# Scan chunks of a bidirectional SSD mixer: three elementwise steps and two sums move from VectorE to GpSimd, one scaling moves from ScalarE to VectorE

## The chip, the cores and the metric

The kernel runs on one core of one Trainium2 chip. The metric is the device time of one execution in microseconds (us), as the median of three runs. A profile of one execution shows for each engine when it worked: TensorE (PE, with its weight loads as PEld), VectorE (DVE), ScalarE (ACT), GpSimd (POOL), and the queue engine SyncE (SP).

## The reference, cut to what matters

Two layers (`DEPTH` = 2) run over 1024 tokens of width 1024 in float32. Each layer has a mixing half and a convolutional FFN half. The mixing half holds dilated attention, a gated MLP (gMLP), and the mixer that the change touches, a Mamba-2 scan in both directions. It has 8 heads of 64 (512 columns), 2 groups, a state of 128, and it works in 8 chunks of 128 tokens:

```
decay_in = exp(where(tri, seg, -inf))              # per head, 128 x 128
y_diag   = einsum(cb, decay_in, xdt)               # inside a chunk
states   = einsum(bc, decay_out, xdt)              # what a chunk adds to the state
h_next   = h * chunk_decay + states                # the scan over chunks
y_off    = einsum(cc, h_prev, exp(acs))            # what earlier chunks give a chunk
y        = y_fwd + y_bwd + d_skip * xs
y        = rmsnorm(y * silu(z)) * out_gain
```

The scan runs once forward and once backward, and `y` takes the outputs of both.

## The kernel before, in words

Every engine has its own instruction stream, written out by hand, and the streams meet at semaphores only. A layer does its input projection, attention (interleaved with the last projection units), the backward state recurrence (chunks 7 to 1, which leaves the backward states in `BW`), then the forward scan over chunks `c` = 0 to 7, then the output projection and the FFN. The change is in the forward scan, and all of it runs twice, once a layer.

For a chunk `c` after the first, TensorE does in this order: the off-diagonal outputs from the forward state `CURF` and the backward state `BW` into PSUM banks 5 and 6 (L895, four matmuls, signals `yo_full`); two sums of the decay exponents (L873, L878); the gMLP mixing (L903, L906, signals `mx_full`); the transposes of the next chunk's input and its B·C products (L862, L865); the new state from the weighted x `XW` into bank 7 (L918, `sf_full`); two more exponent sums for the next chunk; and the diagonal outputs from the masked decays `SEG` into bank 4, in two halves of eight matmuls, one for each group (L930, `yd_full`). The off-diagonal outputs of chunk `c+1` come next and wait for `curf_ready` of chunk `c`.

ScalarE copies the chunk's x (`XS`, L1346) and B·C (`BC`, L1350) out of PSUM, takes the exponentials into `SEG` (L1358, 16 small instructions), scales the backward output from bank 6 into `Y2` (L1368, eight instructions, one for each head) and takes the sums of squares of the chunk before (L1328).

VectorE does, for a middle chunk: `XW` = `XS` · weights (L1853); `CURF` · chunk decay (L1856); `Y1` = bank 5 · decay (L1858); the gMLP gate (L1864); `Y3` = `XS` · `d_skip` (L1865); twice, for each group, the sum of the two directions' decays in `SEG` (L1847) and its product with `BC` (L1848); `CURF` + bank 7 (L1872); `Y1` + `Y3` (L1878); `Y1` + `Y2` (L1881); `Y1` + bank 4 (L1887); and the product with the silu gate `ZG` into `YT` (L1889). The last chunk has no `XW`, no state and no `Y2`, the first no forward state. `step.then(...)` makes the engine wait for the end of the instruction that it just issued.

GpSimd splits the streamed weights only: a loop over 96 units, each in two halves, which takes the high part of a 128x1024 block (L495) and the rest (L497) into one of two slots. A unit waits for its block (`raw_full`) and for a free slot (`w_used`). SyncE's queue brings the next raw block when a half is split (`w_ready`).

Buffers `Y1`, `Y2`, `Y3`, `CURF`, `XW`, `SEG`, `BC`, `XS`, `ZG` and `YT` all lie in SBUF, `bank(n)` in PSUM.

Of the kernel before, what the change touches and what calls it, by code (L numbers as in the profile page):

```python
# [19 lines left out]
F32 = mybir.dt.float32  # L20
F32R = mybir.dt.float32r
ALU = mybir.AluOpType
ACT = mybir.ActivationFunctionType
# [3 lines left out]
DEPTH, SEQ, DM = 2, 1024, 1024  # L27
# [23 lines left out]
NBUCK = 32  # L51
STEPS = NT * AH_
LINKS = NT - 1
G_FIRST = 2 * KT
G_HEAVY = (6, 11, 16, 21, 25, 30)
G_STEP = [10, 12, 10, 10] + [9 if j in G_HEAVY else 7 if j < G_HEAVY[0] else 6 for j in range(4, STEPS)]
# [87 lines left out]
def trunk(nc, xT, xtok, wst, params, consts, onehot, lnrow, table, outT):  # L144
# [10 lines left out]
    with ExitStack() as ctx:  # L155
# [134 lines left out]
        def sem(name):  # L290
            return ctx.enter_context(nc.semaphore(name))
# [32 lines left out]
        t_full, bst_ready, xs_ready = sem("t_full"), sem("bst_ready"), sem("xs_ready")  # L324
        ab_full, curf_ready, y12_done, gt_done = sem("ab_full"), sem("curf_ready"), sem("y12_done"), sem("gt_done")
        far_ready, ldt_ready = sem("far_ready"), sem("ldt_ready")
        exp_ready, w_masked, yo_full, sf_full = sem("exp_ready"), sem("w_masked"), sem("yo_full"), sem("sf_full")
        xw_ready, yd_full, yz_ready, yss_ready = sem("xw_ready"), sem("yd_full"), sem("yz_ready"), sem("yss_ready")
        vn_ready, mx_full, chunk_done, chunk_step = sem("vn_ready"), sem("mx_full"), sem("chunk_done"), sem("chunk_step")
# [17 lines left out]
        def settle(eng):  # L347


            eng.sem_inc(settled, 1)  # L350
# [19 lines left out]
        def per_head(t, w=HD):  # L370

            return t.unsqueeze(2).to_broadcast((P, t.shape[1], w))
# [107 lines left out]
        @block.gpsimd  # L480
        def _(pool):
            pool.sem_inc(w_ready, 2)

            with pool.Fori(0, DEPTH * UNITS // SLOTS) as r:
                for s in range(SLOTS):
                    for hf in range(2):
                        n = (r * SLOTS + s) * 2 + hf
                        pool.wait_ge(raw_full[hf], 16 * (r * SLOTS + s + 1))
                        if hf == 0:
                            pool.wait_ge(w_used, r * SLOTS + s + 1)  # L490
                        hi, lo = (t[:, W_AT[s] + hf * 4 * W_PITCH[s]:W_AT[s] + (hf + 1) * 4 * W_PITCH[s]]
                                  .rearrange("p (k n) -> p k n", k=4)[:, :, 0:UC] for t in (WH, WL))
                        raw = RAW[:, hf, :].rearrange("p (k n) -> p k n", k=4)
                        settle(pool)
                        nc.gpsimd.tensor_copy(hi, raw).then_inc(hi_done, 1)  # L495
                        pool.wait_ge(hi_done, n + 1)
                        nc.gpsimd.tensor_tensor(lo, raw, hi.bitcast(F32), ALU.subtract).then_inc(w_ready, 1)  # L497


        @block.tensor  # L500
# [519 lines left out]
        def _(act):  # L1020
# [115 lines left out]
            for l in range(DEPTH):  # L1136
# [205 lines left out]
                for c in range(NT):  # L1342
                    n, par = l * NT + c, c % 2
                    act.wait_ge(t_full, n + 1)
                    act.wait_ge(yz_ready, n + 1)
                    A(XS[:, par], bank(0), ACT.Copy).then_inc(xs_ready, 1)  # L1346
                    act.wait_ge(w_masked, 2 + n * 2)
                    if c:
                        act.wait_ge(sf_full, l * LINKS + c)
                    A(BC[:].rearrange("p a g n -> p (a g n)"), bank(1), ACT.Copy).then_inc(bst_ready, 1)  # L1350
                    for j in range(4):
                        g, d = divmod(j, 2)
                        act.wait_ge(ab_full, 1 + n * 4 + j + 1)
                        if j == 0:
                            act.wait_ge(yd_full, n + 1)
                        for h in range(4):
                            e = d * 8 + g * 4 + h
                            last = A(SEG[par][:, j, h, :], PS[:, 2 + j % 2, h * P:(h + 1) * P], ACT.Exp,  # L1358
                                     bias=NACS[:, c, e:e + 1])
                        last.then_inc(exp_ready, 1)  # L1360
                        if j == 1:
                            v_scaled(c)
                    if c < LINKS:
                        act.wait_ge(yo_full, n + 1)
                        act.wait_ge(chunk_done, 1 + n)
                        for h in range(HEADS):
                            cols = slice(h * HD, (h + 1) * HD)
                            last = A(Y2[:, cols], PS[:, 6, cols], ACT.Copy, scale=EACS[:, c, 8 + h:9 + h])  # L1368
                        last.then_inc(y2_ready, 1)
                    if c:  # L1370
                        square_sums(c - 1)

# [57 lines left out]
        def _(dve):  # L1430
# [141 lines left out]
            for l in range(DEPTH):  # L1572
# [251 lines left out]
                yss = Steps(dve, yr_step, 2)  # L1824
                yss.begin(l)
                dve.wait_ge(vr_ready, l + 1)
                step = Steps(dve, chunk_step, 6 * NT - 4)
                step.begin(l)
                for i2 in range(NT // 2):
                    for par in range(2):  # L1830
                        c = i2 * 2 + par
                        n, k = l * NT + c, l * LINKS + c

                        def heads(t, lo):

                            return t[:, c, lo:lo + 8].unsqueeze(2).to_broadcast((P, HEADS, HD))

                        def by_head(t):
                            return t.rearrange("p (h e) -> p h e", h=HEADS)


                        def masked():

                            dve.wait_ge(bst_ready, n + 1)
                            for g in range(GROUPS):
                                dve.wait_ge(exp_ready, 2 + n * 4 + 2 * g + 2)
                                step.then(TT(SEG[par][:, 2 * g], SEG[par][:, 2 * g], SEG[par][:, 2 * g + 1], ALU.add))  # L1847
                                TT(SEG[par][:, 2 * g], SEG[par][:, 2 * g], BC[:, 1, g, :].unsqueeze(1).to_broadcast((P, 4, P)),  # L1848
                                   ALU.mult).then_inc(w_masked, 1)

                        dve.wait_ge(xs_ready, n + 1)
                        if c < LINKS:
                            TT(by_head(XW[:]), by_head(XS[:, par]), heads(WST, 0), ALU.mult).then_inc(xw_ready, 1)  # L1853
                        dve.wait_ge(yo_full, n + 1)
                        if 0 < c < LINKS:
                            step.then(TT(by_head(CURF[:]), by_head(CURF[:]), heads(CDEC, 0), ALU.mult))  # L1856
                        if c:
                            TT(by_head(Y1[:]), by_head(bank(5)), heads(EACS, 0), ALU.mult).then_inc(y12_done, 1)  # L1858
                        if c == LINKS:
                            masked()  # L1860
                            y_inverse(0, NT - 1)
                        dve.wait_ge(mx_full, n + 1)
                        dve.wait_ge(zg_full[par], 16 * (l * (NT // 2) + i2 + 1))
                        TT(YT[:, c, INNER:INNER + GW], PS[:, 7, 0:GW], ZG[:, par, 2, :], ALU.mult).then_inc(gt_done, 1)  # L1864
                        step.then(TT(by_head((Y3 if c else Y1)[:]), by_head(XS[:, par]), per_head(par_("d_skip")), ALU.mult))  # L1865
                        if c < LINKS:
                            masked()

                        if c < LINKS:
                            dve.wait_ge(sf_full, k + 1)  # L1870
                            if c:
                                ins = TT(CURF[:], CURF[:], bank(7), ALU.add)  # L1872
                            else:
                                ins = nc.vector.tensor_copy(CURF[:], bank(7))
                            ins.then_inc(curf_ready, 1)
                        if c:
                            dve.wait_ge(y12_done, 1 + k)
                            step.then(TT(Y1[:], Y1[:], Y3[:], ALU.add))  # L1878
                        if c < LINKS:
                            dve.wait_ge(y2_ready, k + 1)  # L1880
                            step.then(TT(Y1[:], Y1[:], Y2[:], ALU.add))  # L1881

                        if c == LINKS:
                            normalise(0)
                            normalise(1)
                        dve.wait_ge(yd_full, 2 + n + 1)
                        TT(Y1[:], Y1[:], bank(4), ALU.add).then_inc(chunk_done, 1)  # L1887
                        dve.wait_ge(chunk_done, 1 + n + 1)
                        TT(YT[:, c, 0:INNER], Y1[:],  # L1889
                           ZG[:, par, 0:2, :].rearrange("p a b -> p (a b)"), ALU.mult).then_inc(yz_ready, 1)  # L1890
                        dve.wait_ge(yz_ready, 2 + n + 1)
                        dve.sem_inc(zg_used, 1)
# [206 lines left out]
```

## Time and profile before

| | us |
|---|---|
| time, median of three runs | 2614.61 |
| lowest and highest | 2613.61, 2614.97 |
| span of the profiled execution | 2612.3 |
| TensorE busy in it | 2557.5 (98%) |
| VectorE busy | 1431.4 (55%) |
| ScalarE busy | 893.8 (34%) |
| GpSimd busy | 726.6 (28%) |

The span runs from the first to the last instruction of the profiled execution. No device time is listed for that one execution apart from its span, which is 2.3 us under the median of the runs. The busy shares are means over the whole span; the scan over chunks is a small part of it, in which the engines' shares are others.

A timeline row reads: start, duration, engine, line, operation, output<-inputs, shape of output<-input, and count; a bracket names an idle time and what ended it. A row of a table by stretches reads: stretch, its length, and for each engine the busy time in it and the number of instructions; then the granted TensorE clock (1.00 is the 2.4 GHz level, 0.50 the 1.2 GHz level), the DMA share and GB/s.

### The profile page before, as it was taken

What the parts mean: (1) busy time and instruction counts of PE and PEld (TensorE: products, weight loads), DVE (VectorE), ACT (ScalarE), POOL (GpSimd) and SP (SyncE); (2) the same over time, 40 slices, a digit from 0 to 9 for tenths busy, and PEclk for the clock granted to TensorE, in tenths of its full rate; (3) what the DMA queues carried; (4) which work ended last, traced back from release to release, by engine and by line L of the source; (5) the groups of instructions that cost most, each with busy time, mean ns of one, the idle gap of its engine ahead of it and who ended that gap; (6) DMA issues with size and microseconds to landing.
All of it is one profiled execution on the core that took longest, in us unless ns stands there. A gap on an engine that the chain in (4) does not pass through costs nothing.

```text
span 2612.3 us, 33401 instructions
## 1 busy us (share of the span) xinstructions
PE 2557.5 (98%) x13362; PEld 2164.1 (83%) x13362; DVE 1431.4 (55%) x1687; ACT 893.8 (34%) x1540; POOL 726.6 (28%) x388
## 2 busy tenths in 40 slices
PE   7999999999999999999999999999999999999999
PEld 6989997788888888888788899887888888888887
DVE  3476559645444444444666755694564444444445
ACT  4335658413111222222234365683232222222221
POOL 3232110033333333333323311101333333333331
PEclk9999999999999999999999999998999999999999
DMA  4433443211111111111123344522111111111112
GB/s 152 129 121 122 150 135 131 77 49 49 49 49 49 49 49 49 49 49 49 62 97 97 97 145 146 161 91 76 54 49 49 49 49 49 49 45 45 48 48 74
DMA packets 72043, 204.64 MB, mean 78 GB/s; under 512 B 5816, under 2 KB 28344, under 8 KB 70456
## 3 DMA queue, kind: packets, MB, share of 16 engines
q1 hardware_dynamic: 51848, 178.13, 20.7%
q10 hardware_dynamic: 20056, 24.51, 3.1%
q8 instruction: 106, 1.74, 0.3%
q14 instruction: 33, 0.27, 0.0%
HBM read 175.32 MB, written 27.30 MB: 78 GB/s over the span
## 4 chain that ended last, share of the span: by engine, by line
PE 85%; DVE 8%; ACT 3%; issue 2%; DMA 1%; SPq 0%; ACTq 0%; DVEq 0%
PE PS L505 23%; PE PS L509 23%; PE PS L508 23%; PE PS L589 3%; PE PS L593 3%; PE PS L592 3%; PE PS L759 2%; PE PS L748 2%; DVE SEG L1847 1%; PE PS L738 1%; ACT LG L1246 1%; PE PS L737 1%; DVE CV L1644 1%; ACT PTX L1253 1%; DMA XTOK<-xtok 1%
## 5 line engine op out<-in xcount | busy, mean ns | idle before, releaser
L505 PE MATMUL PS<-HH,WH 128*128 128x512 f32 x1904 | 747.7, 393 | 0.0
L495 POOL CAST WH<-RAW 128x1024 fp32r<-128x1024 f32 x192 | 237.2, 1236 | 1828.9 <-PE PS L505 1368.2
L508 PE MATMUL PS<-HL,WH 128*128 128x512 f32 x1904 | 744.6, 391 | 0.0
L509 PE MATMUL PS<-HH,WL 128*128 128x512 f32 x1904 | 744.5, 391 | 0.0
L497 POOL TENSOR_TENSOR WL<-RAW,WH 128x1024 fp32r<-128x1024 f32 x192 | 494.6, 2576 | 15.4
L1915 DVE TENSOR_TENSOR X<-PS,X 128x512 f32<-128x512 f32 x384 | 259.0, 689 | 374.6 <-PE PS L509 374.3
L509 PEld LDWEIGHTS PS<-HH,WL 128*128 128x128 f32 x1904 | 357.4, 188 | 79.9
L505 PEld LDWEIGHTS PS<-HH,WH 128*128 128x128 f32 x1904 | 357.8, 188 | 77.9
L508 PEld LDWEIGHTS PS<-HL,WH 128*128 128x128 f32 x1904 | 357.7, 188 | 77.2
L1399 ACT ACTIVATE FPAD<-PS 128x512 f32<-128x512 f32 x176 | 102.5, 595 | 884.6 <-PE PS L509 884.6
L1933 DVE SCALAR_TENSOR_TENSOR CVV<-FPAD,PARM,CVV 128x1024 f32<-128x1024 f32 x44 | 95.3, 2165 | 377.8 <-ACT CVV L1405 377.8
L505 PE MATMUL PS<-AHI,WH 128*128 128x512 f32 x704 | 277.6, 394 | 1.3 <-DVE X L1915 1.3
L509 PE MATMUL PS<-AHI,WL 128*128 128x512 f32 x704 | 277.2, 394 | 0.0
L508 PE MATMUL PS<-ALO,WH 128*128 128x512 f32 x704 | 276.7, 393 | 0.0
L589 PE MATMUL PS<-WH,HH 128*128 128x256 f32 (+1 forms) x896 | 261.3, 292 | 4.6 <-DVE HL L1460 4.2
L593 PE MATMUL PS<-WH,HL 128*128 128x256 f32 (+1 forms) x896 | 254.0, 284 | 0.0
L592 PE MATMUL PS<-WL,HH 128*128 128x256 f32 (+1 forms) x896 | 253.9, 283 | 0.0
L589 PEld LDWEIGHTS PS<-WH,HH 128*128 128x128 f32 x896 | 171.2, 191 | 7.5 <-issue 4.0
L592 PEld LDWEIGHTS PS<-WL,HH 128*128 128x128 f32 x896 | 171.1, 191 | 0.1
L593 PEld LDWEIGHTS PS<-WH,HL 128*128 128x128 f32 x896 | 170.8, 191 | 0.0
L505 PEld LDWEIGHTS PS<-AHI,WH 128*128 128x128 f32 x704 | 132.3, 188 | 32.4 <-DVE X L1915 2.2
L509 PEld LDWEIGHTS PS<-AHI,WL 128*128 128x128 f32 x704 | 132.1, 188 | 31.1
(227 smaller groups left out, 3052.3 us busy)
## 6 DMA issues: line engine op xcount, KB each, us to landing
RAW<-wst SPq DMA_DIRECT2D x192, 512.0 KB, 3.5
TOE<-toe_d SPq DMA_DIRECT2D x64, 512.0 KB, 3.8
XBS<-xbc_d SPq DMA_DIRECT2D x24, 512.0 KB, 4.3
xbc_d<-CV ACTq DMA_DIRECT2D x16, 512.0 KB, 3.8
tok_d<-ST ACTq DMA_DIRECT2D x12, 512.0 KB, 3.5
ZG<-tok_d SPq DMA_DIRECT2D x16, 384.0 KB, 3.6
toe_d<-row_d SPq DMA_DIRECT2D x4, 1024.0 KB, 12.9
X<-xT SPq DMA_DIRECT2D x2, 2048.0 KB, 7.9
```

Source lines behind the costliest of these rows:

```text
L495: nc.gpsimd.tensor_copy(hi, raw).then_inc(hi_done, 1)
L497: nc.gpsimd.tensor_tensor(lo, raw, hi.bitcast(F32), ALU.subtract).then_inc(w_ready, 1)
L505: ins = nc.tensor.matmul(out, wh, xh, start=first, stop=False)
L508: nc.tensor.matmul(out, wh, xl, start=False, stop=False)
L509: return nc.tensor.matmul(out, wl, xh, start=False, stop=last)
L589: ins = nc.tensor.matmul(o, xh, wh, start=(k == 0), stop=False)
L592: nc.tensor.matmul(o, xh, wl, start=False, stop=False)
L593: return nc.tensor.matmul(o, xl, wh, start=False, stop=(k == KT - 1))
L748: last = nc.tensor.transpose(PS[:, 4 + t // 4, (t % 4) * P:(t % 4 + 1) * P], LG[:, j % 2, t * P:(t + 1) * P], ident)
L1399: A(FPAD[:, x % 2, 1 + th * HALF:1 + (th + 1) * HALF], bank(f % 4), ACT.Copy).then_inc(a_free, 1)
L1915: TT(x, bank(4 + i % 4), x, ALU.add).then_inc(b_free, 1)
L1933: step.then(STT(t, FPAD[:, x % 2, 0:SEQ], PARM[:, at:at + 1], t, ALU.mult, ALU.add))
```

## The change

In the scan, GpSimd takes over five instructions of a middle chunk: `XW` = `XS` · weights, `CURF` · chunk decay, `Y3` = `XS` · `d_skip`, `Y3` + `Y2` and `Y3` + `Y1`. VectorE loses these five and takes over the scaling of the backward output, `Y2` = bank 6 · decay, as one instruction, and ScalarE loses its eight. New semaphores are `y3_ready` (the sum is complete), `cd_ready` (the state is decayed) and `p_step` (GpSimd waits for its own instruction). GpSimd's loop over weight units is cut at the unit `IN_U + 1` of each layer, and the scan stands between that unit's split and the next one's. The first chunk has three of the five GpSimd instructions (`XW`, `Y3`, `+Y2`), the last one two (`Y3`, `+Y1`).

```diff
@@ gpsimd
+            def scan(l):
+                step = Steps(pool, p_step, SUM_STEPS)
+                step.begin(l)
+                for c in range(NT):
+                    n, xs = l * NT + c, by_head(XS[:, c % 2])
+                    pool.wait_ge(xs_ready, n + 1)
+                    if c < LINKS:
+                        if c:
+                            pool.wait_ge(sf_full, l * LINKS + c)
+                        nc.gpsimd.tensor_tensor(by_head(XW[:]), xs, per_head(WST[:, c, 0:8]), ALU.mult).then_inc(xw_ready, 1)
+                    if 0 < c < LINKS:
+                        pool.wait_ge(yo_full, n + 1)
+                        nc.gpsimd.tensor_tensor(by_head(CURF[:]), by_head(CURF[:]), per_head(CDEC[:, c, 0:8]), ALU.mult
+                                                ).then_inc(cd_ready, 1)
+                    pool.wait_ge(chunk_done, 1 + n)
+                    step.then(nc.gpsimd.tensor_tensor(by_head(Y3[:]), xs, per_head(par_("d_skip")), ALU.mult))
+                    if c < LINKS:
+                        pool.wait_ge(y2_ready, l * LINKS + c + 1)
+                        ins = nc.gpsimd.tensor_tensor(Y3[:], Y3[:], Y2[:], ALU.add)
+                        if c:
+                            step.then(ins)
+                    if c:
+                        pool.wait_ge(y12_done, 1 + l * LINKS + c)
+                        ins = nc.gpsimd.tensor_tensor(Y3[:], Y3[:], Y1[:], ALU.add)
+                    ins.then_inc(y3_ready, 1)
+                step.end()
+            for l in range(DEPTH):
+                u0 = l * UNITS
+                split_pairs(u0, u0 + IN_U + 1)
+                split(u0 + IN_U + 1, 0)
+                scan(l)
+                split(u0 + IN_U + 2, 1)
+                split_pairs(u0 + IN_U + 3, u0 + UNITS)
@@ scalar
-                    if c < LINKS:
-                        act.wait_ge(yo_full, n + 1)
-                        act.wait_ge(chunk_done, 1 + n)
-                        for h in range(HEADS):
-                            cols = slice(h * HD, (h + 1) * HD)
-                            last = A(Y2[:, cols], PS[:, 6, cols], ACT.Copy, scale=EACS[:, c, 8 + h:9 + h])
-                        last.then_inc(y2_ready, 1)
@@ vector
-                        dve.wait_ge(xs_ready, n + 1)
+                        dve.wait_ge(yo_full, n + 1)
                         if c < LINKS:
-                            TT(by_head(XW[:]), by_head(XS[:, par]), heads(WST, 0), ALU.mult).then_inc(xw_ready, 1)
-                        dve.wait_ge(yo_full, n + 1)
-                        if 0 < c < LINKS:
-                            step.then(TT(by_head(CURF[:]), by_head(CURF[:]), heads(CDEC, 0), ALU.mult))
+                            TT(by_head(Y2[:]), by_head(bank(6)), heads(EACS, 8), ALU.mult).then_inc(y2_ready, 1)
...
-                        step.then(TT(by_head((Y3 if c else Y1)[:]), by_head(XS[:, par]), per_head(par_("d_skip")), ALU.mult))
...
                             if c:
+                                dve.wait_ge(cd_ready, l * (LINKS - 1) + c)
                                 ins = TT(CURF[:], CURF[:], bank(7), ALU.add)
...
-                        if c:
-                            dve.wait_ge(y12_done, 1 + k)
-                            step.then(TT(Y1[:], Y1[:], Y3[:], ALU.add))
-                        if c < LINKS:
-                            dve.wait_ge(y2_ready, k + 1)
-                            step.then(TT(Y1[:], Y1[:], Y2[:], ALU.add))
...
                         dve.wait_ge(yd_full, 2 + n + 1)
-                        TT(Y1[:], Y1[:], bank(4), ALU.add).then_inc(chunk_done, 1)
+                        dve.wait_ge(y3_ready, n + 1)
+                        TT(Y1[:], Y3[:], bank(4), ALU.add).then_inc(chunk_done, 1)
```

## Rows read from the trace of the kernel before

**Rows 1.** Busy time by engine in one middle chunk, 433.31 to 442.56 us.

```profile
433.31:442.56 9.25, 9.02 (x57) 7.75 (x57) 8.86 (x15) 8.14 (x32) 0.00 (x0) 1.00 0.29 101
```

**Rows 2.** Timeline of VectorE over one middle chunk.

```profile
435.88 0.69 DVE L1853 TENSOR_TENSOR XW<-XS,WST 128x512 f32<-128x512 f32 x1
436.49 0.68 DVE L1856 TENSOR_TENSOR CURF<-CURF,CDEC 128x512 f32<-128x512 f32 x1
437.21 0.69 DVE L1858 TENSOR_TENSOR Y<-PS,EACS 128x512 f32<-128x512 f32 x1
437.82 0.41 DVE L1864 TENSOR_TENSOR YT<-PS,ZG 128x256 f32<-128x256 f32 x1
438.15 0.68 DVE L1865 TENSOR_TENSOR Y<-XS,PARM 128x512 f32<-128x512 f32 x1
438.87 0.69 DVE L1847 TENSOR_TENSOR SEG<-SEG 128x512 f32<-128x512 f32 x1
439.59 0.69 DVE L1848 TENSOR_TENSOR SEG<-SEG,BC 128x512 f32<-128x512 f32 x1
440.20 0.68 DVE L1847 TENSOR_TENSOR SEG<-SEG 128x512 f32<-128x512 f32 x1
440.92 0.69 DVE L1848 TENSOR_TENSOR SEG<-SEG,BC 128x512 f32<-128x512 f32 x1
441.53 0.68 DVE L1872 TENSOR_TENSOR CURF<-CURF,PS 128x512 f32<-128x512 f32 x1
...
445.13 0.69 DVE L1853 TENSOR_TENSOR XW<-XS,WST 128x512 f32<-128x512 f32 x1
```

**Rows 3.** Timeline of TensorE over one middle chunk.

```profile
433.36 1.08 PE L895 MATMUL PS<-CURF,XBS 128*128 128x256 f32 x4
434.28 1.03 PE L895 MATMUL PS<-BW,XBS 128*128 128x256 f32 x4
434.96 0.58 PE L873 MATMUL PS<-FAR,IDR 128*128 128x512 f32 x1
...
436.06 1.00 PE L903 MATMUL PS<-ST,PARM 128*128 128x64 f32 x8
436.87 0.36 PE L906 MATMUL PS<-GRP,BST 68*128 68x256 f32 x1
...
438.38 1.10 PE L918 MATMUL PS<-XW,BC 128*128 128x256 f32 x4
439.13 0.58 PE L873 MATMUL PS<-FAR,IDR 128*128 128x512 f32 x1
...
441.67 1.10 PE L930 MATMUL PS<-XS,SEG 128*128 128x64 f32 x8 [0.16 <-DVE SEG L1848]
442.61 1.08 PE L895 MATMUL PS<-CURF,XBS 128*128 128x256 f32 x4
```

**Rows 4.** Timeline of VectorE and GpSimd at the second layer's first norm.

```profile
1318.66 0.68 DVE L1440 TENSOR_TENSOR ACC<-ACC,SQ 128x512 f32<-128x512 f32 x1
...
1319.92 0.87 DVE L1460 TENSOR_TENSOR HL<-HF,HH 128x512 fp32r<-128x512 f32 x1
...
1320.32 2.70 POOL L497 TENSOR_TENSOR WL<-RAW,WH 128x1024 fp32r<-128x1024 f32 x1
1320.71 2.86 DVE L1440 TENSOR_TENSOR ACC<-ACC,SQ 128x512 f32<-128x512 f32 x1
```

**Rows 5.** Timeline of VectorE and GpSimd in the first layer's FFN.

```profile
651.87 2.41 POOL L497 TENSOR_TENSOR WL<-RAW,WH 128x1024 fp32r<-128x1024 f32 x1
653.12 0.69 DVE L1915 TENSOR_TENSOR X<-PS,X 128x512 f32<-128x512 f32 x1 [0.67 <-PE PS L509]
```

**Rows 6.** Busy time and granted clock about the first layer's last chunk.

```profile
474.00:476.00 2.00, 0.55 (x5) 0.58 (x6) 1.93 (x4) 1.98 (x7) 0.00 (x0) 1.00 0.00 0
...
478.00:480.00 2.00, 1.38 (x7) 0.98 (x7) 1.97 (x5) 0.00 (x0) 0.00 (x0) 0.50 0.00 0
```

**Rows 7.** Timeline of TensorE in the second layer's last chunk.

```profile
1767.02 3.20 PE L930 MATMUL PS<-XS,SEG 128*128 128x64 f32 x16 [1.27 <-DVE SEG L1848]
```

More of the change, by code:

```diff
@@ L53 @@
 LINKS = NT - 1
+SUM_STEPS = NT + LINKS - 1
 G_FIRST = 2 * KT
@@ L326, in trunk @@
         far_ready, ldt_ready = sem("far_ready"), sem("ldt_ready")
+        y3_ready, p_step, cd_ready = sem("y3_ready"), sem("p_step"), sem("cd_ready")
         exp_ready, w_masked, yo_full, sf_full = sem("exp_ready"), sem("w_masked"), sem("yo_full"), sem("sf_full")
@@ L482, in _, with split @@
             pool.sem_inc(w_ready, 2)
[L484 to L497, printed above, removed]
+            def split(u, s):
+                for hf in range(2):
+                    n = u * 2 + hf
+                    pool.wait_ge(raw_full[hf], 16 * (u + 1))
+                    if hf == 0:
+                        pool.wait_ge(w_used, u + 1)
+                    hi, lo = (t[:, W_AT[s] + hf * 4 * W_PITCH[s]:W_AT[s] + (hf + 1) * 4 * W_PITCH[s]]
+                              .rearrange("p (k n) -> p k n", k=4)[:, :, 0:UC] for t in (WH, WL))
+                    raw = RAW[:, hf, :].rearrange("p (k n) -> p k n", k=4)
+                    settle(pool)
+                    nc.gpsimd.tensor_copy(hi, raw).then_inc(hi_done, 1)
+                    pool.wait_ge(hi_done, n + 1)
+                    nc.gpsimd.tensor_tensor(lo, raw, hi.bitcast(F32), ALU.subtract).then_inc(w_ready, 1)
@@ new lines, in split_pairs, with by_head @@
+            def split_pairs(first, end):
+                with pool.Fori(first // SLOTS, end // SLOTS) as r:
+                    for s in range(SLOTS):
+                        split(r * SLOTS + s, s)
+            def by_head(t):
+                return t.rearrange("p (h e) -> p h e", h=HEADS)
+            def scan(l):
[24 more added lines that the diff above has]
+                step.end()
@@ L1826, in _ @@
                 dve.wait_ge(vr_ready, l + 1)
-                step = Steps(dve, chunk_step, 6 * NT - 4)
+                step = Steps(dve, chunk_step, 2 * NT)
                 step.begin(l)
```

## The prediction, made before the changed kernel ran

> **What bounds the kernel now.** The busy shares come first: TensorE works through 98% of the span, so only a stretch in which it waits, or in which its order is held by another engine, can give anything back. The scan over chunks is such a stretch. The table by stretches gives one middle chunk [rows 1]: 9.25 us, TensorE 9.02, VectorE 8.86, ScalarE 8.14, GpSimd nothing, clock 1.00. Two engines look full there, and the reader is to see which one really is. The timeline of VectorE [rows 2] shows starts that follow one another at 0.61 us (next instruction independent) or 0.72 us (it waits for the one before), 0.33 after the 256-wide gate, with no wait for another engine anywhere, and the next chunk's L1853 starts 9.25 us after this one's. So VectorE sets the period. TensorE [rows 3] waits for it: the second half of the diagonal outputs (L930) stood idle for L1848. Without such waits its order would take 1.60 for the off-diagonal outputs, 1.10 for four exponent matmuls, 2.32 to the state matmuls, 0.75 for these, at most 1.10 for the next four exponent matmuls, and twice 0.94 for the diagonal halves: 8.75 us. So the floor is 0.50 us under today's period, however much VectorE is relieved.
>
> **The change, part by part.** *VectorE loses* XW (0.61), the decay of the state (0.72), d_skip (0.72) and two sums; five instructions from L1872 to the next chunk take 3.60, so 0.72 each, 1.44. It gains Y2 at 0.61, like L1858, which has the same kind of operands. New sum 9.25 - 3.49 + 0.61 = 6.37 us. That alone would leave TensorE's 8.75 as the bound.
>
> *ScalarE loses* eight scalings. It stays below the others at 8.14 busy and less, so that is worth nothing.
>
> *GpSimd gains* five instructions of 128x512 with two SBUF inputs. No row shows that width. The 128x1024 subtraction takes 2.41 us undisturbed [rows 5]. Half of that is 1.20 if nothing in it is fixed, 2.41 if all is; I take 1.37 (below). Five are about 6.9 us, under 8.75: by its own work GpSimd would not be the bound. Its weight splits neither hide nor cost anything: it has no work in the chunks [rows 1].
>
> *What the instructions cost each other* is the point on which the sum turns. On the rows of the second layer's norm [rows 4], L1440, which reads two SBUF tiles, takes 0.68 us alone. Issued at 1320.71 while GpSimd's subtraction was in flight, it took 2.86. The GpSimd instruction, issued at 1320.32 while L1460 (again two SBUF tiles) ran until 1320.79, took 2.70 instead of 2.41. So they don't share: the later one stands until the earlier one lets go, and each gets its turn between two of the other's. L1440 ends at 1323.57, so it began in earnest at 1322.89: the GpSimd instruction held what they share for 1322.89 - 1320.79 = 2.10 us of its length, leaving 0.31 outside. At half the width I take a hold of 1.05 and a length of 1.05 + 0.31 = 1.37. The hold is at least 1.05 and at most 2.10; VectorE's 0.41 for 256 columns and 0.69 for 512 [rows 2] leave a fixed part of 0.13 only, which speaks for the lower end. L1915, which reads PSUM and one SBUF tile, took its usual 0.69 inside such a subtraction, and the subtraction took 2.41 [rows 5]. So only VectorE's instructions with two SBUF inputs collide. In the changed chunk these are the four on SEG (L1847, L1848, twice) and the gate L1889. Y2, Y1, the gMLP gate, the state sum and the sum with bank 4 read PSUM and pass freely.
>
> The Trainium skill (SBUF — State Buffer, "Who interferes with whom") says that the second of such a pair blocks fully for the whole instruction of the first. By that rule the time would be that of the whole-length rival below; the trace agrees that the second blocks, but shows 2.10 us of 2.41 held.
>
> **A middle chunk laid out.** Zero is the end of the off-diagonal outputs (435.31 in [rows 3]). GpSimd starts the state's decay at 0.06 and d_skip at 1.4, which lets go at about 2.62. VectorE does Y2 and Y1 by 1.28, waits for the gMLP product, which ends 437.23 - 435.31 = 1.92, and issues the first SEG instruction at 0.06 + 0.33 later, 2.31. Then they alternate, since each is queued before the other ends: SEG sum 2.62 to 3.31, GpSimd +Y2 to 4.36, SEG product to 5.05, +Y1 to 6.10, SEG sum to 6.79, the next chunk's XW to 7.84, SEG product to 8.53. Undisturbed the four would end at 2.31 + 0.72 + 0.61 + 0.72 + 0.69 = 5.05. They end 3.48 us late. Queued behind them: the second diagonal half, 0.06 + 0.94, then the off-diagonal outputs and all up to the gMLP product, 437.23 - 433.36 = 3.87, which starts the next round. Cycle undisturbed: 0.06 + 0.33 + 2.74 + 0.06 + 0.94 + 3.87 = 8.00, hidden under TensorE's 8.75. With the collisions: 8.00 + 3.48 = 11.48, and this is the new bound, 2.23 over 9.25. L1889 meets no GpSimd work: by then XW is done and the next decay waits for the next off-diagonal outputs. The sum with bank 4 waits for the diagonal outputs, not for GpSimd, whose last sum ended at 6.1; the state sum ends at 9.1, before TensorE is ready for it.
>
> *Sum.* Chunks 1 to 5: 5 x 2.23 = 11.2. Chunk 6 lacks the next XW among its four: 2.23 - 1.05 = 1.2. In the last chunk the two GpSimd instructions that collide cost about what VectorE's two lost ones (1.44) save, and the first chunk has no period to lengthen: 0. Per layer 12.4, both layers 24.8; I take 24.
>
> *The clock.* TensorE would idle after the first diagonal half for over 2 us in every middle chunk. The one place in the scan where it idles long now is the last chunk: busy for 0.55 of 2 us, and 2 us on the granted clock is 0.50 [rows 6]; in the second layer L930 follows an idle 1.27 us, and its 16 matmuls then take 3.20 instead of twice 1.10 [rows 3, 7]. On the cycle lie 0.94 + 3.87 = 4.8 us of TensorE's work. Between no fall and a fall in all six middle chunks, at 1.45 times, the cost is 0 to 6 x 2.2 = 13 us per layer. The idle time per chunk is longer than the one that went before a fall, but the chunk around it is fuller; I take somewhat under half, 5 per layer, 10 in all.
>
> Forecast: 2614.6 + 24 + 10 = 2648.6, say 2648 us, slower. The span of the profiled execution, 2612.3, lies 2.3 under the median of the runs; the increments are put on the median.
>
> **The rivals.** *The collision does not bite* (other side: faster). If GpSimd's instructions fall outside VectorE's four, or the pair passes at this width and with these strided operands, TensorE's floor decides: 0.50 x 6 plus 1.44 in the last chunk, 4.4 per layer, 2606 us. Against it stands that three of five GpSimd instructions become ready exactly while SEG is being done, and that [rows 4] show the block at VectorE's very width. It decides if the four SEG instructions together are delayed by less than 0.75 us (8.75 - 8.00); one collision is enough to spoil it. Chance 0.10.
>
> *Only two collide in each chunk.* The next XW slips behind the last SEG product if GpSimd starts it 0.5 us later than laid out. Then 1.18 x 6 = 7 per layer, 2629 us. For it: GpSimd's pace between dependent instructions is not shown at this width. Chance 0.12.
>
> *The collisions as laid out, the clock holds:* 2638 us. For it: rows of middle chunks have the clock at 1.00. Chance 0.22.
>
> *GpSimd holds for its whole 1.37 us.* Each wait on +Y2, +Y1 and XW grows by 0.32 and that on d_skip by 0.13: 1.1 us more in each of five chunks, 0.8 in chunk 6, 12.6 in both layers, 2661 us. The rows speak against it with 2.10 of 2.41. Chance 0.06. (It is what the Trainium skill says in SBUF — State Buffer, "Who interferes with whom".)
>
> *The clock falls in every middle chunk:* 13 per layer in place of 5, 2664 us and more if the stretches at 0.50 take in other work. Chance 0.06, above the range for the most part.
>
> *The gains and collisions cancel* (about one collision per chunk): 2614 to 2620. Chance 0.04. A change without effect can be ruled out, since VectorE has no slack in the chunk and loses 2.9 us of work.
>
> **How the numbers follow.** The forecast has 0.40 as the likeliest case, its own range 2640 to 2657. About 0.2%, 5 us, is what can be told from no change here. Slower: 0.40 + 0.12 + 0.22 + 0.06 + 0.06 = 0.86; same 0.04; faster 0.10. The range runs from the two-collision case with a little room, 2622, to a little over the whole-length case, 2666, and leaves out the faster case, the cancelled one and most of the one with the clock down in every chunk: 0.10 + 0.04 + 0.06 = 0.20.
>
> **What would show it right or wrong.** Right: the period of a middle chunk at 11 to 12 us; L1847 and L1848 at their new lines lasting about 1.7 us instead of 0.69 in alternation with GpSimd instructions that last up to 2 us, while Y2, Y1 and the PSUM sums keep 0.69; TensorE idle over 2 us ahead of the second diagonal half, released by the SEG product; stretches of granted clock 0.50 inside the scan. Wrong: SEG at 0.69 beside GpSimd at work, and a period of 8.75; or a GpSimd instruction well off 1.37 us; or the sum with bank 4 waiting for GpSimd, which would make GpSimd's own chain the bound.

## The result, and the profile after

The changed kernel takes 2636.41 us (median of four runs, 2633.14 to 2638.55) against 2614.11 for the kernel before beside it: 1.0086 times as long, 95% interval 1.0074 to 1.0099. It is slower by 22.3 us, where 34 (24 + 10) were forecast. The profiled execution is the longest of the four, 2638.55 us with a span of 2636.8, against a span of 2612.3 before. The first part of its page:

```profile
PE 2565.3 (97%) x13362; PEld 2172.5 (82%) x13362; DVE 1429.2 (54%) x1631; ACT 871.6 (33%) x1428; POOL 816.8 (31%) x458
```

VectorE is busy longer than the work it was left with would need, as its lengths below show. **Where the 24.5 us of the two spans lie** was read from the starts of the same instructions in both traces. The scans, from the first chunk's output gate to the last's, took 64.5 us in each layer before; now they take 82.8 and 73.8, so 18.3 + 9.3 = 27.6 us more. Both layers' attention and FFN agree to 0.1 us. The start of the run is 2.4 us shorter now, and the stretches about the scans differ by +0.8 and -2.3, +0.6 and 0.2 us; such pieces differ by as much between profiles of one kernel.

The table of busy time by stretches shows a middle chunk of the second layer and one of the first; it answers to [rows 1], with the same columns.

```profile
1736.29:1747.13 10.84, 8.81 (x57) 7.68 (x56) 9.12 (x10) 6.50 (x25) 6.38 (x5) 1.00 0.26 85
439.36:452.73 13.37, 11.93 (x57) 10.16 (x56) 8.51 (x10) 6.45 (x24) 6.38 (x5) 0.76 0.22 70
```

VectorE has ten instructions instead of 15 and is busy 9.12 us instead of 8.86. GpSimd has its five. The period is 10.84 us at full clock, and 13.37 in a chunk whose mean clock is 0.76. The timeline of the first of these, with VectorE, GpSimd and the diagonal and off-diagonal products of TensorE, answers to [rows 2, 3].

```profile
1737.36 0.69 DVE L1893 TENSOR_TENSOR Y<-PS,EACS 128x512 f32<-128x512 f32 x1 [0.37 <-PE PS L942]
1737.40 1.04 POOL L523 TENSOR_TENSOR CURF<-CURF,CDEC 128x512 f32<-128x512 f32 x1 [4.30 <-PE PS L942]
1738.40 1.04 POOL L526 TENSOR_TENSOR Y<-XS,PARM 128x512 f32<-128x512 f32 x1
1739.28 0.42 DVE L1901 TENSOR_TENSOR YT<-PS,ZG 128x256 f32<-128x256 f32 x1 [0.64 <-PE PS L953]
1739.52 1.27 POOL L529 TENSOR_TENSOR Y<-Y,Y 128x512 f32<-128x512 f32 x1
1739.62 1.72 DVE L1887 TENSOR_TENSOR SEG<-SEG 128x512 f32<-128x512 f32 x1
1740.87 1.61 POOL L534 TENSOR_TENSOR Y<-Y,Y 128x512 f32<-128x512 f32 x1
1741.38 1.66 DVE L1888 TENSOR_TENSOR SEG<-SEG,BC 128x512 f32<-128x512 f32 x1
1742.45 1.49 POOL L520 TENSOR_TENSOR XW<-XS,WST 128x512 f32<-128x512 f32 x1
1742.96 1.53 DVE L1887 TENSOR_TENSOR SEG<-SEG 128x512 f32<-128x512 f32 x1
1743.18 1.08 PE L977 MATMUL PS<-XS,SEG 128*128 128x64 f32 x8 [1.02 <-DVE SEG L1888]
1744.52 0.69 DVE L1888 TENSOR_TENSOR SEG<-SEG,BC 128x512 f32<-128x512 f32 x1
1745.13 0.68 DVE L1909 TENSOR_TENSOR CURF<-CURF,PS 128x512 f32<-128x512 f32 x1
1745.27 1.10 PE L977 MATMUL PS<-XS,SEG 128*128 128x64 f32 x8 [1.01 <-DVE SEG L1888]
1746.21 1.08 PE L942 MATMUL PS<-CURF,XBS 128*128 128x256 f32 x4
1746.41 0.69 DVE L1918 TENSOR_TENSOR Y<-Y,PS 128x512 f32<-128x512 f32 x1 [0.60 <-PE PS L977]
1747.13 0.69 DVE L1920 TENSOR_TENSOR YT<-Y,ZG 128x512 f32<-128x512 f32 x1
```

Follow the middle lines in order of start. GpSimd and VectorE take turns: +Y2 (L529), SEG sum (L1887), +Y1 (L534), SEG product (L1888), XW (L520), SEG sum. VectorE's three take 1.72, 1.66 and 1.53 us instead of 0.69, so 1.03 + 0.97 + 0.84 = 2.84 us late. The fourth, 1744.52, has GpSimd done ahead of it and takes 0.69. VectorE's instructions with a PSUM operand take 0.69 or less throughout, Y2 (L1893) beside the running decay too. TensorE stands 1.02 us before the first diagonal half and 1.01 before the second, both released by a SEG product.

How long each GpSimd instruction holds follows from VectorE's true start, 0.69 before its end. +Y2 lets go at 1741.34 - 0.69 = 1740.65, 0.14 before its own end. +Y1 holds from 1741.34 to 1742.35, 1.01 us, and ends 0.13 later. XW holds from 1743.04 to 1743.80, 0.76 us, and ends 0.14 later. The other way round, +Y1 ends 1.14 us after the SEG sum that held it up (1742.48 against 1741.34), though such a sum takes 1.27 by itself. So what was held up has about 0.13 us less to do once it is released. Whether the first one lets go early, or the first part of the held-up one passes beforehand, no run separates; what a meeting costs is the same in both readings.

The clock answers to [rows 6]. Three stretches of the first layer, by the same table:

```profile
433.00:436.00 3.00, 2.12 (x13) 1.48 (x11) 2.97 (x3) 0.03 (x1) 2.31 (x2) 1.00 0.00 0
436.00:439.00 3.00, 2.36 (x10) 2.28 (x11) 1.54 (x3) 2.39 (x9) 0.00 (x0) 0.59 0.00 0
439.00:442.00 3.00, 3.00 (x9) 2.37 (x8) 1.02 (x2) 0.67 (x3) 0.00 (x0) 0.50 0.27 74
```

TensorE was idle for 0.88 of the 3 us ahead of the fall, and the granted clock then is 0.50, the 1.2 GHz level. The chain of waits (start, length, what) shows what that costs; its first two lines are the first chunk's, without the fall:

```profile
412.37 1.10 PE PS L977 x8
413.47 1.78 PE PS L942 x8
...
434.41 1.46 DVE SEG L1887
436.64 1.97 PE PS L977 x8
438.60 3.52 PE PS L942 x8
443.66 0.84 PE PS L950 x8
```

The later lines are the chunk with the fall: the second diagonal half takes 1.97 instead of 1.10, the off-diagonal outputs 3.52 instead of 1.78, together 2.6 us; by the gMLP product (L950) the clock is back, 0.84. The period of such a chunk was 13.37, so 2.53 over 10.84.

### The profile page after: what moved, and what is told of

Read it like the earlier page. It is cut to its first block, busy times and chain, and to the rows that moved or that the text cites. A ratio compares the mean times of both kernels' runs of the same rounds, so it can differ in the third digit from the quotient of the medians.

```text
span 2636.8 us, 33232 instructions
## 1 busy us (share of the span) xinstructions
PE 2565.3 (97%) x13362; PEld 2172.5 (82%) x13362; DVE 1429.2 (54%) x1631; ACT 871.6 (33%) x1428; POOL 816.8 (31%) x458
## 4 chain that ended last, share of the span: by engine, by line
PE 87%; DVE 7%; ACT 3%; issue 2%; DMA 1%; SPq 0%; ACTq 0%; DVEq 0%
PE PS L552 23%; PE PS L556 22%; PE PS L555 22%; PE PS L636 3%; PE PS L640 3%; PE PS L639 3%; PE PS L806 2%; PE PS L795 2%; DVE SEG L1887 2%; DVE SEG L1888 1%; PE PS L942 1%; PE PS L977 1%; PE PS L785 1%; ACT LG L1293 1%; PE PS L784 1%
```

## The experiments

The table gives the periods of the chunks in us, from one output gate to the next, in each profile's first layer (chunks 1 to 5, then 6, then the last), and the two scans' lengths.

| kernel | chunks 1 to 5 | 6 | last | scans |
|---|---|---|---|---|
| before | 9.41 9.25 9.24 9.25 9.25 | 9.24 | 8.90 | 64.5, 64.5 |
| changed | 11.70 13.43 13.37 13.12 11.96 | 11.18 | 8.08 | 82.8, 73.8 |
| changed, second profile | 11.70 13.45 13.31 11.76 12.24 | 9.99 | 8.08 | 80.5, 73.8 |
| XW late | 9.98 11.67 9.99 9.99 10.58 | 11.06 | 8.37 | 71.6, 69.7 |
| XW and sums late | 9.65 8.80 8.81 8.80 8.81 | 8.81 | 7.69 | 61.4, 61.4 |
| narrow GpSimd | 8.36 8.35 8.33 8.34 8.35 | 8.34 | 7.55 | 57.6, 57.6 |
| sums back on VectorE | 9.07 8.43 8.44 9.20 9.14 | 8.56 | 7.77 | 60.6, 60.6 |
| two steps only | 8.72 8.59 8.41 8.41 8.41 | 8.41 | 8.17 | 59.1, 58.8 |
| four matmuls between | 10.83 10.84 10.84 10.84 10.83 | 10.56 | 8.09 | 72.8, 72.8 |

In the changed kernel's second layer four of the five were 10.83 or 10.84 and one 12.20.

**XW waits until VectorE's four SEG instructions are done.** One collision is taken away by making GpSimd late; its wait is the edit.

```diff
                         if c:
                             pool.wait_ge(sf_full, l * LINKS + c)
+                            pool.wait_ge(w_masked, 2 + n * 2)
                         nc.gpsimd.tensor_tensor(by_head(XW[:]), ...
```

> The changed kernel, with one wait more: GpSimd starts the next chunk's XW only when VectorE's four SEG instructions are done. One of three collisions goes. Theory: the second SEG sum falls from 1.52 to 0.69 us, the period at the full clock from 10.84 to about 10.0, 0.83 x 5 in each layer, 8 us, and with TensorE's idle time shorter by as much some of the half clock goes too: 2624 us (2618 to 2630). Rival (GpSimd's own lateness sets the period, so anything later on GpSimd costs): XW comes later, TensorE's state matmuls wait for it, 2636 us or more.

Measured: 2620.39 us (2618.55 to 2623.86), ratio 1.0030, interval 1.0017 to 1.0042. The timeline of a middle chunk (SEG sum L1888, SEG product L1889, XW L521):

```profile
1713.35 1.73 DVE L1888 TENSOR_TENSOR SEG<-SEG 128x512 f32<-128x512 f32 x1
1715.11 1.66 DVE L1889 TENSOR_TENSOR SEG<-SEG,BC 128x512 f32<-128x512 f32 x1
1716.69 0.68 DVE L1888 TENSOR_TENSOR SEG<-SEG 128x512 f32<-128x512 f32 x1
1717.40 0.69 DVE L1889 TENSOR_TENSOR SEG<-SEG,BC 128x512 f32<-128x512 f32 x1
...
1718.26 1.04 POOL L521 TENSOR_TENSOR XW<-XS,WST 128x512 f32<-128x512 f32 x1 [2.04 <-DVE SEG L1889]
```

The third SEG instruction is back at 0.68, the other two are as they were, and the undisturbed period is 9.99: 8.00 + 1.03 + 0.97 = 10.00. So the period follows the collisions one by one, and the undisturbed cycle of the prediction, 8.00, has the right size. Chunk 6 of the changed kernel, which has no next XW, shows the same: 9.99 in the second layer. The longer periods of this run are chunks with a lower clock, 0.89 in the one of 11.67.

**The sums wait as well**, so that none of the three meets SEG:

```diff
+                            pool.wait_ge(w_masked, 2 + n * 2)
                         nc.gpsimd.tensor_tensor(by_head(XW[:]), ...
...
+                    pool.wait_ge(w_masked, 2 + n * 2 + 2)
                     if c < LINKS:
                         pool.wait_ge(y2_ready, l * LINKS + c + 1)
```

> The changed kernel, with two waits more: GpSimd starts +Y2, +Y1 and the next chunk's XW only when VectorE's four SEG instructions of the chunk are done. No collision with SEG is left. Theory: SEG at 0.69 us throughout, the cycle through SEG falls to 8.0 to 8.6 us, TensorE's own order (8.75 us at most) is the bound, granted clock 1.00, and the time is 2602 to 2612 us, faster than the kernel before. Rival (GpSimd's lateness): the sum with bank 4 waits for GpSimd by over 1 us, Y2 and Y1 of the next chunk come late, periods of 10 us and more, 2625 us and up.

Measured: 2599.57 us (2599.01 to 2605.30), ratio 0.9956, interval 0.9942 to 0.9970: faster than the kernel before, and just under the expected 2602 to 2612. Its timeline (SEG sum L1889, +Y2 L531, +Y1 L536, sum with bank 4 L1920):

```profile
1721.07 0.69 DVE L1889 TENSOR_TENSOR SEG<-SEG 128x512 f32<-128x512 f32 x1
...
1722.62 1.27 POOL L531 TENSOR_TENSOR Y<-Y,Y 128x512 f32<-128x512 f32 x1 [2.74 <-DVE SEG L1890]
1723.97 1.27 POOL L536 TENSOR_TENSOR Y<-Y,Y 128x512 f32<-128x512 f32 x1
...
1725.34 0.69 DVE L1920 TENSOR_TENSOR Y<-Y,PS 128x512 f32<-128x512 f32 x1 [2.25 <-POOL Y L536]
```

All collisions on SEG are gone, with the same work on the same engines. The bound is now a chain through GpSimd's sums, not TensorE's order as expected: VectorE waits 2.25 us for +Y1, at 8.81 us per chunk. The clock did not fall in chunks 1 to 6 of either scan; in the last chunk it did, as in the kernel before (a mean of 0.72 against 0.80 in the first layer).

**GpSimd's instructions cut to eight columns** in chunks 1 to 7, which leaves most of the arithmetic of the five steps out; `cut` takes the first of each head's 64 columns:

```diff
-                    n, xs = l * NT + c, by_head(XS[:, c % 2])
+                    n, xs = l * NT + c, by_head(XS[:, c % 2])[:, :, 0:1 if c else HD]
...
-                        ins = nc.gpsimd.tensor_tensor(Y3[:], Y3[:], Y2[:], ALU.add)
+                        ins = nc.gpsimd.tensor_tensor(cut(Y3), cut(Y3), cut(Y2), ALU.add)
```

> The changed kernel, with GpSimd's instructions in chunks 1 to 7 cut to one column of each head's 64 (8 columns of 512); the other columns keep what the buffers held, so that this leaves out most of that arithmetic. All waits and instructions stay. Theory: without long holds SEG is at 0.7 to 0.9 us, the period is TensorE's floor, 8.6 to 8.8 us, the clock stays at 1.00, 2602 to 2608 us. Rival (semaphores and issue on GpSimd, not the length of its instructions, set the period): over 2620 us.

Measured: 2599.75 us (2595.55 to 2600.44), ratio 0.9948, interval 0.9931 to 0.9964. The stretch of one middle chunk:

```profile
1721.40:1729.75 8.35, 8.35 (x57) 7.68 (x56) 6.28 (x10) 6.54 (x25) 1.15 (x5) 1.00 0.31 110
```

TensorE is busy all of it, VectorE 6.28, and GpSimd's five take 1.15 us together. With GpSimd's cost all but gone the change would gain, and TensorE's own order needs 8.35 us, not 8.75 or the expected 8.6 to 8.8; so the time lies under the expected 2602 to 2608.

**Y2 alone moved to VectorE**, on the kernel before, with all else left as it was there:

```diff
+                        if c < LINKS:
+                            TT(by_head(Y2[:]), by_head(bank(6)), heads(EACS, 8), ALU.mult).then_inc(y2_ready, 1)
```

> The kernel before, with the scaling of the backward output alone moved from ScalarE to VectorE. Theory (VectorE sets the period before, ScalarE is off the path): the period goes from 9.25 by one start-to-start of 0.61 to 9.86 us, 0.61 x 7 x 2 = 8.5 us: 2622 us (2619 to 2626). Rival (ScalarE's eight scalings held the chunk up): 2614 us or less.

Measured: 2618.54 us (2615.63 to 2621.55), ratio 1.0020, interval 1.0011 to 1.0030; the stretch of one middle chunk:

```profile
1732.03:1741.87 9.84, 9.03 (x58) 7.74 (x56) 9.46 (x15) 6.52 (x25) 0.00 (x0) 1.00 0.27 95
```

One instruction of 0.61 us more makes the period 9.25 + 0.59. VectorE did set the period before, and relieving ScalarE (8.14 to 6.52 busy) gives nothing. The time lies just under the expected 2619 to 2626: a scan is longer by 3.1 us (67.6 against 64.5), not by 0.61 x 7 = 4.3, as its last chunk is shorter (8.55 against 8.90).

**Decay and d_skip alone on GpSimd**, on the kernel before: XW, the sums and Y2 stay where they were. The GpSimd part that remains:

```diff
+                    if 0 < c < LINKS:
+                        pool.wait_ge(yo_full, n + 1)
+                        nc.gpsimd.tensor_tensor(by_head(CURF[:]), by_head(CURF[:]), per_head(CDEC[:, c, 0:8]), ALU.mult
+                                                ).then_inc(cd_ready, 1)
+                    pool.wait_ge(chunk_done, 1 + n)
+                    ins = nc.gpsimd.tensor_tensor(by_head(Y3[:]), xs, per_head(par_("d_skip")), ALU.mult)
+                    ins.then_inc(y3_ready, 1)
```

> The kernel before, with only the state's decay and d_skip moved to GpSimd (XW and the sums stay on VectorE, the scaling of the backward output on ScalarE). Both start at the end of the off-diagonal outputs and end about 2.1 us later, before VectorE's first SEG instruction. Theory: no collision, VectorE has 9.25 - 1.44 = 7.8 us, TensorE's order with its 8.35 us or ScalarE's 8.14 us of work is the bound, 8.4 to 8.8 us a chunk: 2596 to 2605 us. Rival (moving any elementwise work of the chunk to GpSimd costs): 2614 us or more.

Measured: 2600.68 us (2598.81 to 2601.20), ratio 0.9952, interval 0.9938 to 0.9966. Its timeline (decay L517, d_skip L520, XW L1885, SEG sum L1879) and, as a second view, the stretch of that chunk:

```profile
1725.65 1.09 POOL L517 TENSOR_TENSOR CURF<-CURF,CDEC 128x512 f32<-128x512 f32 x1 [5.87 <-PE PS L927]
1725.98 1.30 DVE L1885 TENSOR_TENSOR XW<-XS,WST 128x512 f32<-128x512 f32 x1
1726.70 1.49 POOL L520 TENSOR_TENSOR Y<-XS,PARM 128x512 f32<-128x512 f32 x1
1728.14 0.68 DVE L1879 TENSOR_TENSOR SEG<-SEG 128x512 f32<-128x512 f32 x1
```

```profile
1725.15:1733.56 8.41, 8.41 (x58) 7.75 (x56) 8.09 (x13) 8.03 (x33) 2.54 (x2) 1.00 0.36 109
```

The time is in the expected range, but not for want of collisions: two take place, on XW and on d_skip. SEG is free, VectorE has 8.09 us, and TensorE is busy throughout.

**The sums back on VectorE, and XW late**, on the changed kernel (Y2 stays on VectorE):

```diff
+                            pool.wait_ge(w_masked, 2 + n * 2)
                         nc.gpsimd.tensor_tensor(by_head(XW[:]), ...
...
+                            step.then(TT(Y1[:], Y1[:], Y3[:], ALU.add))
+                        if c < LINKS:
+                            dve.wait_ge(y2_ready, k + 1)
+                            step.then(TT(Y1[:], (Y1 if c else Y3)[:], Y2[:], ALU.add))
```

> The changed kernel with the two sums back on VectorE (after the state sum) and XW on GpSimd only after VectorE's SEG instructions: GpSimd keeps XW, decay and d_skip, none of them beside SEG. Theory: VectorE has 6.37 + 1.44 = 7.8 us, no SEG instruction is held up, the sums may wait once for XW, TensorE's order as the narrow run showed it (8.35 us) is the bound, 8.4 us a chunk: 2594 to 2600 us, at or a little under the run in which XW and both sums were late (2599.6). Rival (VectorE and GpSimd still meet, at the sums and the gate): over 8.8 us a chunk, 2600 to 2612 us.

Measured: 2604.26 us (2598.86 to 2606.43), ratio 0.9965, interval 0.9951 to 0.9979. Its timeline (XW L519, a sum L1906, gate L1916):

```profile
1734.57 1.04 POOL L519 TENSOR_TENSOR XW<-XS,WST 128x512 f32<-128x512 f32 x1 [3.69 <-DVE SEG L1878]
1734.91 1.24 DVE L1906 TENSOR_TENSOR Y<-Y,Y 128x512 f32<-128x512 f32 x1
...
1737.64 1.47 DVE L1916 TENSOR_TENSOR YT<-Y,ZG 128x512 f32<-128x512 f32 x1
```

The collisions have moved to a sum (1.24) and to the gate (1.47), and the period varies from 8.43 to 9.20. The time misses the expected 2594 to 2600, and the rival named with it holds. The scans are longer than in the run with two steps only, 60.6 against 59.1 and 58.8; the times of the two kernels overlap.

**Matmuls in TensorE's idle time**, three sizes. Between the diagonal halves of chunks 1 to 6 TensorE multiplies constants into bank 5, once `Y1` has been taken from it, to hold the clock up; nobody reads the result. The first took float32 operands:

```diff
+                        if g and 0 < c < LINKS:
+                            pe.wait_ge(y12_done, 1 + l * LINKS + c)
+                            for _ in range(FILL):
+                                nc.tensor.matmul(bank(5), ident, CST[:, 0:4 * P], start=True, stop=True)
                         pe.wait_ge(w_masked, 2 + n * 2 + g + 1)
```

> The changed kernel, with eight more matmuls of 128x512 (about 1.85 us at the full clock) of constants into a PSUM bank that is free at that point, in TensorE's order between the two halves of the diagonal outputs of chunks 1 to 6; their result is overwritten. Theory (the collisions set a period of 10.84 us, and the half clock adds what the first layer's chunks show above that): the granted clock stays at 1.00 through both scans, middle chunks take 10.8 us in both layers, and the time falls by about 11 us, to 2625 us (2621 to 2630). Rival A (the half clock follows the waits and costs nothing): the time stays at 2636 us. Rival B (TensorE's order has no 1.85 us to spare): chunks lengthen, 2640 us and more.

Measured with `FILL = 8`: 2697.07 us (2694.93 to 2699.74), ratio 1.0323, interval 1.0305 to 1.0340. It failed by its size: one such matmul took 0.88 us, and the period grew to 16.49 us per chunk. The clock stayed at 1.00 in chunks 1 to 6, but nothing about its price follows. The second took the round-float32 constants that the kernel's exponent matmuls use, again eight:

```diff
-                                nc.tensor.matmul(bank(5), ident, CST[:, 0:4 * P], start=True, stop=True)
+                                nc.tensor.matmul(bank(5), IDR[:, :], FAR[:, 0, :].unsqueeze(1).to_broadcast((P, 4, P)), ...
```

> The changed kernel, again with eight matmuls of 128x512 of constants between the two halves of the diagonal outputs of chunks 1 to 6, now in the data type in which one takes 0.23 us (1.85 us in all; in e1_fill one took about 0.88 us, so that TensorE's order itself grew to 16.5 us a chunk and the question stayed open). Theory: the clock stays at 1.00 in both scans, middle chunks take 10.84 us in both layers, and the time falls by about the 12 us that the chunks of the changed kernel take above 10.84 us: 2625 us (2621 to 2630). Rival A (the half clock costs nothing): 2636 us. Rival B (no room for 1.85 us): 2640 us and more.

Measured: 2634.95 us (2633.90 to 2638.91), ratio 1.0090, interval 1.0075 to 1.0105. Its timeline in the first layer (filler L978, second diagonal half L982, SEG product L1893):

```profile
443.67 2.09 PE L978 MATMUL PS<-FAR,IDR 128*128 128x512 f32 x8
444.12 0.69 DVE L1893 TENSOR_TENSOR SEG<-SEG,BC 128x512 f32<-128x512 f32 x1
445.60 1.00 PE L982 MATMUL PS<-XS,SEG 128*128 128x64 f32 x8
```

The clock stayed at 1.00 in chunks 1 to 6 of both scans, and their periods were 11.44 to 11.47. The SEG product ended at 444.81, and the second half, which needs nothing else, started at 445.60: the filler itself was late by the 0.6 us that the period is over 10.84. So what the clock gave was spent on the filler, and the time misses the expected 2621 to 2630. Third, with `FILL = 4` in place of 8, run beside a repetition of the changed kernel as it is:

> The changed kernel with four matmuls in place of e5_fill_short's eight (0.93 us between the halves of the diagonal outputs). In e5_fill_short the eight began when the first half was through and ended 0.6 us after the last SEG product, so a chunk took 11.45 us in both layers, with the clock at 1.00 throughout: what the clock gave, the longer order took. Four end before that product. Theory: no chunk is longer than 10.84 us for them, the clock mostly stays at 1.00 in the scans, and the time is 2622 to 2629 us. If four are too few to hold the clock, some chunks of 12 to 13.4 us stay and the time lies between that and the changed kernel's 2636 us. Rival (the half clock costs nothing): 2636 us with chunks of over 11 us at the full clock.

> The changed kernel once more, unchanged, beside e9_fill_four on one chip: a second profile of it. Theory (the collisions are fixed by the order, the clock's falls are not): every chunk that runs wholly at 1.00 takes 10.84 us again; the number of chunks over 12 us differs from the six of the first profile; the median lies within 2633 to 2639 us.

Measured: 2633.39 us (2631.25 to 2634.58), ratio 1.0078, interval 1.0065 to 1.0092, against 2635.60 (2632.51 to 2637.08), ratio 1.0084, interval 1.0071 to 1.0098, for the changed kernel. The first lies above the expected 2622 to 2629, the second where it was expected; but its expectation miscounts the first profile, which has four chunks over 12 us and not six, and the second profile has four again. Of four matmuls, a middle chunk of the first layer and one of the second:

```profile
425.16:436.00 10.84, 9.79 (x61) 8.27 (x59) 9.11 (x10) 6.52 (x25) 6.38 (x5) 1.00 0.26 86
...
1728.85:1739.69 10.84, 9.78 (x61) 8.28 (x60) 9.11 (x11) 6.52 (x25) 6.39 (x5) 1.00 0.25 86
```

Here the filler hides, the clock holds, and the period of chunks 1 to 5 is 10.84 in both layers: that is the price of three collisions with nothing else. In chunk 6, which has two, the filler does not hide: 10.56, against 9.99 in the changed kernel at clock 1.00. So the collisions alone would make a scan 5 x 10.84 + 9.99 + 8.09 = 72.3 us, an estimate from these periods. With the filler the scans take 72.8 us each, together 8.7 less than in the changed kernel's second profile (80.5 + 73.8). The whole execution is only 4.3 less in these two profiles (span 2630.6 against 2634.9), as it is 1.7 longer before the first attention, 1.4 ahead of the second attention and 1.4 between scans and FFN; and the medians differ by 2.2, with ranges that overlap. So the clock costs 8.7 us, and 9.7 against the estimate of 72.3, in the scans of that profile; how much of it is in the median, between 2 and 10 us, stays open.

## Why the prediction came out as it did

The direction, the engine, and the mechanism were shown; the forecast 2648 was 11.6 us too high. The measured 2636.41 lies under the likeliest case's own 2640 to 2657 and nearest to the rival in which the clock holds, 2638. That nearness is chance: the clock fell, and the collisions cost less than laid out. The terms are these.

*VectorE sets the period before:* right, shown by Y2 alone (9.84 us).

*TensorE's floor, 8.75:* mis-sized. Narrow GpSimd instructions gave 8.35. The starts in that run's trace show which terms taken from [rows 3] are too long: 2.10 to the state matmuls (1723.19 to 1725.29), not 2.32; 1.73 for the two diagonal halves together (1727.10 to 1728.83), not 1.88; and 0.68 for the state matmuls, not 0.75. The rival in which the collision doesn't bite was priced with it, 2606; that run took 2599.75.

*GpSimd's length, 1.37 with a hold of 1.05:* mis-sized. Undisturbed, the sums take 1.27, and XW, decay and d_skip, whose second operand is one value per head, 1.04. In the chunk shown +Y2 held 1.13, +Y1 1.01 and XW 0.76. The two ends, 1.05 to 2.10, were worked out from one shape at twice the width [rows 4, 5]; +Y1 and XW lie below them.

*Four collisions, 3.48 us late:* three, 2.84 us. The step that failed is d_skip's 0.31: it ended at 1739.44, before the first SEG sum was issued at 1739.62, because decay and d_skip are 0.33 us shorter each than assumed. That is 0.31 of the 0.64 us between 3.48 and 2.84; the rest is in the shorter holds. Without that meeting +Y2 comes ahead of the first SEG sum and not behind it; from there the turns +Y2, SEG, +Y1, SEG, XW, SEG are as laid out, and the PSUM operands pass as laid out. The period, 8.00 + 2.84 = 10.84, is the measured one to 0.01; with one collision less 10.00 against 9.99. Against 9.25 each chunk costs 1.59, not 2.23, and the two scans at full clock, by the estimate above, cost 2 x (72.3 - 64.5) = 15.6 us, not 24.

*TensorE idle over 2 us ahead of the second half:* it is 1.02 + 1.01, one before each half. The prediction had the first half pass without a wait; it waits too, as +Y2 and +Y1 both come ahead of the first SEG product.

*The clock, 10 us:* 12.0 in the first profile (82.8 + 73.8 - 2 x 72.3) and 9.7 in the second. The size is right but not its shape. It was taken as somewhat under half of a fall in every chunk, in both layers alike; the first layer lost 10.5 and the second 1.5. One chunk with a full fall costs 2.53 us, where 2.2 was priced. Why two layers with the same instructions differ was not settled.

*The sum:* 34 forecast, 15.6 + 12.0 = 27.6 in the scans of the profile. Of the other -3.1 us, in stretches that the change doesn't touch, no run shows the cause.

*The rivals.* Only two collide (2629) has no support in the changed kernel, but the run with XW late is just that case and took 2620. The whole-length hold falls as it was priced, at 1.37 for each meeting: the three cost VectorE 1.03, 0.97 and 0.84. Counted as above, each lets go 0.13 or 0.14 us ahead of its recorded end, and two of them start holding only when VectorE lets go. The Trainium skill (SBUF — State Buffer, "Summary: rules for kernel authors") has the second instruction blocked until the first finishes, where VectorE's has two SBUF inputs and GpSimd's reads SBUF. The trace agrees on which pairs block, SEG with +Y2 and not Y2 with the decay, but counted as above shows 1.01 us held of 1.27 and 0.76 of 1.04. That the clock holds (2638) is refuted by the stretches at 0.50; that it falls in every middle chunk (2664) does not hold either, as four of the second layer's five took 10.83 or 10.84. That the sum with bank 4 would wait for GpSimd, named as a sign of error, is absent in the changed kernel and is what comes next once the collisions are gone (8.81 us, with 2.25 of waiting).

## What to carry to other kernels

In this kernel work given to GpSimd was free only where VectorE did not read two SBUF tiles at that time on the path that sets the period: price each meeting by the GpSimd instruction's hold, and count meetings, not busy time. The same five instructions made the kernel 0.86% slower, or 0.44% faster with two waits that keep three of them off VectorE's urgent four. Two moved steps brought the period to 8.41 us, close to the 8.35 of TensorE's own order; moving all five with the two waits bought nothing more (0.9956 against 0.9952, with intervals that overlap) and put the next chain on GpSimd.

## What the runs showed of the hardware beyond that

- A GpSimd product of 128x512 with a second operand of one value per head took 1.04 us, a sum of two full tiles 1.27; with eight columns 0.21 to 0.34. A quarter of the 4497 ns that the Trainium skill (GPSIMD Engine Reference, "Elementwise — side-by-side cycle accounting") gives for a sum four times as wide would be an estimate of 1.12, between the two.
- A matmul of 128x512 in plain float32 took 0.88 us; eight in round float32 took 2.09, so 0.26 each.
- The granted clock fell after two idle pieces of about 1 us in 10.84, repeatedly in the first layer and once in the second; with four short matmuls in the second piece it did not fall in these chunks. With XW late, pieces of 1.04 and 0.16 us are left in 9.99, and it still fell in both layers (a mean of 0.89 in one chunk of each). In the changed kernel's two profiles the chunks 1 to 5 with a mean clock of 0.98 to 1.00 all took 10.83 or 10.84 us.
